# Halved pieces in the opening of a two-block kernel, fewer gate products, reordered value products, and early pieces at phase ends

## What was changed

In the opening the first four pieces are loaded, cast and subtracted in halves with counters of their own, the gains and the first two chunks of x are issued from ScalarE's queue instead of SyncE's, and the common constants and the other parameters come behind all first pieces. Three products on the cleared accumulator run on TensorE ahead of the first piece, and GpSimd adds to that accumulator only after them. The forget gate's weights are laid out so that high and low weights stand side by side in one load; there are two products per k-tile in place of three, and VectorE adds the two parts. The value products of the forgetting attention keep their number and are issued alternately for two heads. At the ends of some phases the next phase's pieces are cast and subtracted before or between the steps of the last unit's epilogue. Several waits on the last unit of a phase become waits on the unit whose tiles are read, and the chain of the forget gate on VectorE moves behind the first LRU and pooling steps.

```diff
-        wf_s = sb("w_f_split", [P, 2, KT, HEADS], F32R)
+        wf_s = sb("w_f_split", [P, 2 * KT * HEADS], F32R)
...
+        wf_parts = wf_s[:].rearrange("p (q a n) -> p a q n", q=4, a=2)
+        wf_high_part, wf_low_part = wf_parts[:, 0], wf_parts[:, 1]
+        w_f4 = w_f.rearrange("p (q r) n -> p q (r n)", q=4)
...
             if first:
                 for s in range(ph.ppu - 1):
                     first(ph, 0, 0, s)
-            if pending:
+            if first:
+                pending(lambda: first(ph, 0, 0, ph.ppu - 1))
+            elif pending:
                 pending()
-            if first:
-                first(ph, 0, 0, ph.ppu - 1)
...
-        def threaded(eng, pending, ph, piece, stages, started=0, once=None, begin=0):
+        def threaded(eng, pending, ph, piece, stages, started=0, once=None, begin=0, tail=None):
...
+                        elif s < ph.ppu and tail:
+                            tail(j + ahead - U)
...
-            def finish():
-                for step in stages(ph, last, U - 1):
+            def finish(between=None):
+                steps = stages(ph, last, U - 1)
+                for step in steps[:-1]:
                     step()
+                if between:
+                    between()
+                steps[-1]()
             return finish
...
-            sp.dma_start(par[:, 0:ng], A["params"][:, 0:ng]).then_inc(in_gain, 16)
+            p0 = BY["proj_0"]
+
+            def half_piece(j, s, half):
+                src, at = source(p0, 0, j, s), slot(p0, j, s)
+                dst = raw[:, at, :].rearrange("p (t n) -> p t n", t=4)
+                landed = raw_full[at] if half else in_half[2 * s + j]
+                sp.dma_start(dst[:, 2 * half:2 * half + 2, :], src[:, 2 * half:2 * half + 2, :]).then_inc(landed, 16)
+            for j in range(2):
+                half_piece(j, 0, 0)
+                half_piece(j, 0, 1)
...
                 sp.dma_start(tiles(G, k, n), x_v[:, k:k + n, :]).then_inc(in_x[c], 16)
-            first_piece(0, 0)
-            x_chunk(0, 0, 2)
-            x_chunk(1, 2, 2)
-            first_piece(1, 0)
-            for s in range(1, 4):
-                x_chunk(s + 1, 4 * s, 4)
-                if s == 3:
-                    sp.dma_start(common[:], A["common"]).then_inc(in_common, 16)
-                    sp.dma_start(par[:, ng:NPAR], A["params"][:, ng:NPAR]).then_inc(in_par, 16)
+            for half in range(2):
+                x_chunk(2 + half, 4 + 2 * half, 2)
+                half_piece(0, 1, half)
+            for half in range(2):
+                half_piece(1, 1, half)
+            for s in range(2, 4):
+                x_chunk(s + 2, 4 * s, 4)
                 for j in range(2):
                     first_piece(j, s)
+            sp.dma_start(common[:], A["common"]).then_inc(in_common, 16)
+            sp.dma_start(par[:, ng:NPAR], A["params"][:, ng:NPAR]).then_inc(in_par, 16)
...
-                pe.wait_ge(split_done, piece_no(ph, i, j, s) + 1 + RING)
+                halved = ph.name == "proj_0" and s < 2
+                if halved:
+                    pe.wait_ge(half_low, 2 * s + j + 1)
+                else:
+                    pe.wait_ge(split_done, piece_no(ph, i, j, s) + 1 + RING)
                 for k in range(4):
+                    if halved and k == 2:
+                        pe.wait_ge(split_done, 2 * s + j + 1 + RING)
                     if need_tile:
                         need_tile(s, j, k)
...
+            pe.wait_ge(acc_reset, 1)
+            for _ in range(3):
+                last = nc.tensor.matmul(pm[:, 3, :], sqacc[:, 0, 0:P], sqacc[:].rearrange("p o n -> p (o n)"),
+                                        start=True, stop=True)
+            last.then_inc(warmed, 1)
...
             pe.wait_ge(wf_low, 1)
             for k in range(KT):
-                nc.tensor.matmul(pm[0:HEADS, 0, 0:S], wf_s[:, 0, k, :], act_a[:, k, 0:S], start=(k == 0), stop=False)
-                nc.tensor.matmul(pm[0:HEADS, 0, 0:S], wf_s[:, 0, k, :], act_a[:, k, S:2 * S], start=False,
-                                 stop=False)
-                last = nc.tensor.matmul(pm[0:HEADS, 0, 0:S], wf_s[:, 1, k, :], act_a[:, k, 0:S], start=False,
-                                        stop=(k == KT - 1))
+                c = 8 * HEADS * (k // 4) + HEADS * (k % 4)
+                nc.tensor.matmul(pm[0:5 * HEADS, 0, 0:S], wf_s[:, c:c + 5 * HEADS], act_a[:, k, 0:S], start=(k == 0),
+                                 stop=(k == KT - 1), skip_group_check=True)
+                last = nc.tensor.matmul(pm[0:HEADS, 0, 0:S], wf_s[:, c:c + HEADS], act_a[:, k, S:2 * S], start=False,
+                                        stop=(k == KT - 1), skip_group_check=True)
             last.then_inc(f_logits, 1)
...
+                pe.wait_ge(epi_done, BY["proj_b"].unit0 + 2 + 5 + c // 2)
...
                 for e in range(2):
-                    qk = slice(HD * e, HD * e + HD)
-                    pt = flat3(G, 29)[:, e]
-                    nc.tensor.matmul(pm[qk, 0, 0:P], G[:, 22, qk], pt[:, 0:P], start=True, stop=True)
-                    nc.tensor.matmul(pm[qk, 0, P:S], G[:, 22, qk], pt[:, P:2 * P], start=True, stop=False)
-                    last = nc.tensor.matmul(pm[qk, 0, P:S], G[:, 22, P + HD * e:P + HD * e + HD], pt[:, 2 * P:3 * P],
-                                            start=False, stop=True)
+                    nc.tensor.matmul(pm[heads[e], 0, 0:P], G[:, 22, heads[e]], pt[:, e, 0:P], start=True, stop=True)
+                for e in range(2):
+                    nc.tensor.matmul(pm[heads[e], 0, P:S], G[:, 22, heads[e]], pt[:, e, P:2 * P], start=True,
+                                     stop=False)
+                for e in range(2):
+                    last = nc.tensor.matmul(pm[heads[e], 0, P:S], G[:, 22, P + HD * e:P + HD * e + HD],
+                                            pt[:, e, 2 * P:3 * P], start=False, stop=True)
                 last.then_inc(at_o, 1)
...
+                pe.wait_ge(epi_done, BY["stick"].unit0 + 5 + h // 2 + 2)
...
+            ng = COL["g_mlp"]
+            act.dma_start(par[:, 0:ng], A["params"][:, 0:ng]).then_inc(in_gain, 16)
+            for c in range(2):
+                act.dma_start(tiles(G, 2 * c, 2), x_v[:, 2 * c:2 * c + 2, :]).then_inc(in_x[c], 16)
             nc.scalar.preload_act_table(ACT.Square)
-            act.wait_ge(in_gain, 16)
             p0, pa = BY["proj_0"], BY["proj_a"]
-            piece(p0, 0, 0, 0)
+
+            def first_half(j, s):
+
+                at = slot(p0, j, s)
+                act.wait_ge(in_half[2 * s + j], 16)
+                nc.scalar.copy(wh[:, at, 0:2 * S], raw[:, at, 0:2 * S]).then_inc(half_high, 1)
+
+            def second_half(j, s):
+
+                at = slot(p0, j, s)
+                act.wait_ge(raw_full[at], 16)
+                nc.scalar.copy(wh[:, at, 2 * S:4 * S], raw[:, at, 2 * S:4 * S]).then_inc(high_ready, 1)
             for s in range(4):
-                if s:
+                if s < 2:
+                    first_half(0, s)
+                else:
                     piece(p0, 0, 0, s)
+                if s == 0:
+                    act.wait_ge(in_gain, 16)
                 for k in range(4 * s, 4 * s + 4):
-                    if k in (0, 2, 4, 8, 12):
-                        act.wait_ge(in_x[(0, 2, 4, 8, 12).index(k)], 16)
+                    if k in (2, 6):
+                        second_half(0, s)
+                    if k in X_CHUNKS:
+                        act.wait_ge(in_x[X_CHUNKS.index(k)], 16)
                     nc.scalar.activation(act_a[:, k, 0:S], G[:, k, :], ACT.Copy,
                                          scale=pcol("g_mix", k)).then_inc(hi0, 1)
-                piece(p0, 0, 1, s)
+                if s < 2:
+                    first_half(1, s)
+                    second_half(1, s)
+                else:
+                    piece(p0, 0, 1, s)
                 nc.scalar.activation(tiles(G, 16 + 4 * s, 4), tiles(G, 4 * s, 4), ACT.Square).then_inc(sq0_ready, 1)
             act.wait_ge(zeroed, 1)
-            act.wait_ge(in_par, 16)
...
+            act.wait_ge(in_par, 16)
             act.wait_ge(in_wf, 16)
-            nc.scalar.copy(wf_s[:, 0], w_f).then_inc(wf_high, 1)
+            nc.scalar.copy(wf_high_part, w_f4).then_inc(wf_high, 1)
             ended = []
             fill = fed(pend, [BY["proj_b"], BY["gates_a0"], BY["gates_a1"]], piece, epilogue, ended, BY["mix_a0"])
...
+                                     bias=pcol("lru_conv_b", c)).then_inc(lru_base, 1)
+            lru_first(0)
             act.wait_ge(f_biased, 1)
             link(nc.scalar.activation(G[0:HEADS, 30, :], PJ[0:HEADS, 32, :], ACT.Abs))
...
-                nc.scalar.activation(tile(G, 16), PJ[:, c, :], ACT.Identity, scale=pcol("lru_conv_w", 12 + c),
-                                     bias=pcol("lru_conv_b", c)).then_inc(lru_base, 1)
+                    lru_first(c)
...
```

(165 more changed lines are left out.)

2 lines of the change are left out of this document (removed).

## What the kernel has to compute

```python
def first_block(x, norm_mix_g, w_in, ...):
    xn = rms_norm(x, norm_mix_g[l])
    proj = xn @ w_in[l]
    xa, xpool, xsc, qkv, f_logit, gate_logits = jnp.split(proj, split_pts, axis=-1)
    y_a, y_b, y_c = rglru_branch(xa, ...), pool_branch(xpool, ...), shortconv_branch(xsc, ...)
    y_d = forgetting_attention(qkv, f_logit, f_bias, q_g, k_g)   # q.k + cumsum(log_sigmoid(f_logit + f_bias)), softmax, p @ v
    gates = jax.nn.sigmoid(gate_logits.reshape(b, s, N_BRANCH, d))
    merged = jnp.sum(gates * jnp.einsum('bskw,kwd->bskd', ys, w_branch[l]), axis=2)
    x = x + merged @ w_out[l]
    h = rms_norm(x, norm_mlp_g[l]) @ w_mlp_up[l]
    return x + jnp.square(jax.nn.relu(h)) @ w_mlp_down[l]

def second_block(x, p, ...):
    proj = rmsnorm(h, g_mix_pre) @ w_in
    ya = dilated_mixture_attention(qa, ka, va) @ w_branch_a
    yb = stick_breaking_attention(qb, kb, vb) @ w_branch_b
    h = h + rmsnorm((gate_a * ya + gate_b * yb) @ w_out, g_mix_post)
    up = causal_depthwise_conv_2(rmsnorm(h, g_ffn_pre) @ w_up, conv_w, conv_b)
    f = (jax.nn.gelu(gate_ff, approximate=True) * value) @ w_down
    h = h + rmsnorm(f, g_ffn_post)
    return h + jax.nn.sigmoid(h @ w_ple_gate) * (p @ w_ple_in)
```

## The kernel as it stood

| what | value |
|---|---|
| median of three runs | 2948.34 us (2947.45 to 2948.97) |
| profiled execution, its own time | 2947.66 us |
| its span | 2945.6 us |
| TensorE products (PE) | 2920.3 us busy, 99%, 17298 instructions |
| VectorE (DVE) | 1922.7 us, 65% |
| ScalarE (ACT) | 1511.9 us, 51% |
| GpSimd (POOL) | 235.2 us, 8% |
| DMA | 545.94 MB, mean 185 GB/s |

### Profiler output for the unedited kernel

The page is one execution under the profiler, slowest core; times in us unless marked ns, Lnnn a source line. Parts: engine busy times, 40 slices in busy tenths (PEclk is TensorE's granted clock), DMA queues, the critical chain, the costliest instruction groups (busy, mean ns, idle before and its releaser), DMA issues. The chain is left out here.

```text
span 2945.6 us, 48845 instructions
## 1 busy us (share of the span) xinstructions
PE 2920.3 (99%) x17298; PEld 2572.5 (87%) x17298; DVE 1922.7 (65%) x2200; ACT 1511.9 (51%) x1892; POOL 235.2 (8%) x199
## 2 busy tenths in 40 slices
PE   8999999999999999999999999999999999999999
PEld 7888898988888888888888888988888888888888
DVE  6596665656665656656656666655787567757775
ACT  5576654454544444444544446545665455545564
POOL 3010020102101010000200000001000000010021
PEclk9999999999999999999999999999999999999999
DMA  8666667666566566666565555656565666566555
GB/s 239 164 179 181 171 187 222 185 178 192 186 191 189 186 192 192 190 188 189 182 194 184 166 160 164 187 178 207 157 207 177 195 191 186 186 191 187 185 157 172
DMA packets 543782, 545.94 MB, mean 185 GB/s; under 512 B 17224, under 2 KB 542032, under 8 KB 543664
## 3 DMA queue, kind: packets, MB, share of 16 engines
q1 hardware_dynamic: 541184, 537.32, 59.5%
q0 software_dynamic: 2480, 7.10, 0.9%
HBM read 542.25 MB, written 2.11 MB: 185 GB/s over the span
## 5 line engine op out<-in xcount | busy, mean ns | idle before, releaser
L1579 DVE TENSOR_TENSOR w_low<-raw,w_high 128x1024 fp32r<-128x1024 f32 x1016 | 1265.3, 1259 | 788.8 <-ACT w_high L1046 783.9
L1046 ACT CAST w_high<-raw 128x1024 fp32r<-128x1024 f32 x1016 | 1054.5, 1050 | 999.9 <-PE ps_gemm L676 949.5
L671 PE MATMUL ps_gemm<-act_a,w_high 128*128 128x512 f32 x4448 | 1435.5, 395 | 13.8 <-DVE act_a L1784 10.0
L671 PE MATMUL ps_gemm<-act_b,w_high 128*128 128x512 f32 x3208 | 1044.8, 395 | 3.0 <-DVE w_low L1579 2.4
L676 PEld LDWEIGHTS ps_gemm<-act_a,w_low 128*128 128x128 f32 x4608 | 862.5, 188 | 152.4
L676 PE MATMUL ps_gemm<-act_a,w_low 128*128 128x256 f32 x4608 | 992.4, 279 | 0.0
L676 PE MATMUL ps_gemm<-act_b,w_low 128*128 128x256 f32 x3520 | 778.8, 279 | 0.0
L671 PEld LDWEIGHTS ps_gemm<-act_a,w_high 128*128 128x128 f32 x4448 | 713.9, 188 | 59.8 <-issue 12.9
L676 PEld LDWEIGHTS ps_gemm<-act_b,w_low 128*128 128x128 f32 x3520 | 652.4, 189 | 96.9
L671 PEld LDWEIGHTS ps_gemm<-act_b,w_high 128*128 128x128 f32 x3208 | 524.4, 188 | 46.4 <-issue 1.8
L1649 DVE TENSOR_TENSOR summ<-ps_gemm,bcopy 128x512 f32<-128x512 f32 x220 | 150.6, 684 | 8.5 <-ACT bcopy L1061 8.5
(11 more groups left out here) (281 smaller groups left out, 1210.8 us busy)
## 6 DMA issues: line engine op xcount, KB each, us to landing
raw<-in_w_in SPq DMA_DIRECT2D x352, 512.0 KB, 4.2
raw<-in_w_up SPq DMA_DIRECT2D x176, 512.0 KB, 3.5
raw<-in_w_mlp_up SPq DMA_DIRECT2D x128, 512.0 KB, 3.9
raw<-in_w_mlp_down SPq DMA_DIRECT2D x128, 512.0 KB, 3.5
raw<-in_w_down SPq DMA_DIRECT2D x88, 512.0 KB, 3.5
raw<-in_w_out SPq DMA_DIRECT2D x64, 512.0 KB, 4.8
raw<-in_w_branch SPq DMA_DIRECT2D x32, 512.0 KB, 4.3
raw<-in_w_ple_gate SPq DMA_DIRECT2D x32, 512.0 KB, 3.4
```

What stands on the lines that cost most here:

```text
L671: nc.tensor.matmul(ps[:, g, t, :], wh[:, at, o:o + P], x, start=first, stop=False, skip_group_check=True)
L1046: nc.scalar.copy(wh[:, at, :], raw[:, at, :]).then_inc(high_ready, 1)
L1579: nc.vector.tensor_tensor(wl[:, at, :], raw[:, at, :], wh[:, at, :].bitcast(F32), ALU.subtract).then_inc(split_done, 1)
```

## Forecast, written ahead of the run

TensorE, busy 2920.3 of 2945.6 us, was taken to set the time. Opening 4.5, gate logits 1.8 and waits 3.7 us sum to 10.0 us, from 2948.3 to 2938.3 us, range 2934.0 to 2943.5.

## Timing with the edit

The kernel needs nearly the same time, 0.46% less.

The changed kernel takes 2934.39 us (median of six, 2933.32 to 2935.23) beside 2947.09 us for the kernel before in the same comparison (median of six, 2946.61 to 2948.97): 12.7 us less, ratio 0.9954 with a 95% interval of 0.9944 to 0.9964. Some executions of either kernel show a mean granted clock of 0.999 and run some 1.6 us longer, so that the medians mix two kinds; where the clock stays at 1.000, as in both profiled executions, the spans are 2931.4 to 2932.0 us for the changed kernel (three executions) and 2944.6 to 2946.1 us for the kernel before (fourteen, recorded beside the experiments), 13.8 us apart in the medians.

The account below looks back on a forecast made before the run.

Parts of the forecast that it names:

- The opening: that an earlier start stays a lead: Opening up to the first products: first product 2.7 us earlier and slow stretch gone, 4.7 us together, counted as 4.5 us.
- The early products: 2.0 us: Opening: three products on the cleared accumulator put TensorE's slow first stretch, costing 2.0 us, into idle time.
- The gate logits: 1.8 us: Forget-gate logits, 16 rounds of three products: dropping one of three saves 0.113 us a round, 1.8 us.
- The value products: 0: Value products of the forgetting attention: same count and size, only another order, so 0 gained.
- The waits: 3.7 us of 6.0 us: TensorE's waits: 3.4 us for low halves, 1.3 us each before LRU and stick products; 3.7 of 6.0 us counted.
- The way to a slower kernel: Unit ends: VectorE delays low halves 0.3 us at each of some 40, giving 2951 us; chance of slower 0.03.

## Review

### Why the prediction was right in its direction and wrong in its terms

The main cause of the measured gain is that TensorE no longer waits for low halves, and in two places for gated sums, where one phase ends and the next begins. With the phase ends of before put back alone, the changed kernel took 2941.75 us instead of 2934.39 us, and its trace falls behind by 7.1 us at those ends; that is half of the 14.2 us between the profiled executions. The gains given below for the gate logits, the value products, the LRU and the stick products are read from the two traces aligned product by product; no run put those parts back alone.

- **The forecast** was 2938.3 us, 10.0 us less than before, from 4.5 us for the opening, 1.8 us for the gate logits and 3.7 us for waits. Measured were 2934.39 us, 12.7 us less. The direction was right. The sum was too small because its terms missed in opposite ways: the opening brought 1.9 us instead of 4.5 us, the waits 9.4 us instead of 3.7 us, and the value products, put at nothing, 1.1 us. That the sum came near the measured time is in part luck, as the errors offset each other.
- **The opening: that an earlier start stays a lead.** The prediction read the start well: first product at 6.0 us forecast, 6.50 us measured, 8.74 us before. The step that failed was taking only 0.2 us off for the way of x and the weights through ScalarE and VectorE. Product by product the lead reached 3.9 us at 13 us and fell back to 1.9 us by the end of the first phase. There VectorE sets the pace, and GpSimd's sums of squares (for the first normalisation) hold VectorE up: a multiply-subtract on x of 0.48 us takes up to 1.54 us beside a sum, a subtraction of 1.21 us up to 2.30 us. TensorE ran ahead of it and then waited 3.3 us. With seven of the eight sums left out, so that the first normalisation is over fewer features, the first phase closed 3.9 us earlier (29.64 instead of 33.57 us) and the kernel took 2930.44 us. With the opening of before put back it took 2936.34 us, 1.95 us more than the changed kernel. The Trainium skill, page "SBUF — State Buffer", section "Who interferes with whom", says that a VectorE instruction with two SBUF inputs contends with a GpSimd instruction that reads SBUF, and that such contention on the shared ports is an exclusive lock. The trace agrees: the longest multiply-subtract, 1.54 us, starts 0.05 us after a sum of 1.31 us and ends 0.28 us after it, and without the sums the longest takes 0.48 us.
- **The early products: 2.0 us.** They do remove the slow first pairs (0.63 us instead of 1.05 us and more). But without them the changed kernel took 2934.09 us, and its first phase closed only 0.66 us later, since TensorE had been going to wait for VectorE anyway. With seven of the eight sums left out, leaving the early products out as well cost 0.9 us by the times and 1.4 us by the traces, still under 2.0 us.
- **The gate logits: 1.8 us.** The lead grows by 1.8 us at that place, from 0.34 to 0.23 us a round. The wider weight load (40 columns instead of 8) cost nothing that shows: a product takes 276 to 281 ns, 276 to 280 ns before.
- **The value products: 0.** That step was wrong: with the same products in another order the lead grows by 0.27 us at each of four blocks, 1.1 us in all (1.07 us to 0.80 us a block). The two heads write different halves of the partitions and are now issued alternately, where it was three in a row for one head. The Trainium skill, page "TensorEngine Tiling (Array Packing)", section "Key Properties", says that different tiles can load weights and multiply in parallel; no run here shows whether this is the cause.
- **The waits: 3.7 us of 6.0 us.** Three errors lie in this term. It left 1.4 us of waits for gated sums out of the list, which ended at the same phase ends. It took a discount, where nearly all went: eight waits with 6.1 us listed (five for low halves, two for gated sums, one before the first products of the stick-breaking attention) disappeared. And it took the listed idle time for the price: those eight gave back 8.6 us (7.1 us at the phase ends, 1.5 us before the stick products), 0.3 us more for each. At the first block's merge, the end looked at closely, 1.26 us came back for 1.00 us listed: after the wait the first product starts 0.16 us later than the idle time says, and its group takes 0.80 us instead of 0.70 us. The opening with seven of the sums left out gives a like figure: of four waits three went, and 3.0 us of listed time with them, and 3.9 us came back. The LRU gave 0.8 us more.
- **The way to a slower kernel,** small delays from VectorE at some 40 unit ends, did not show (0.3 us at each of 40 would be 2950.3 us from the forecast, not the 2951 us stated): between 675 and 1770 us of the kernel before the lead does not change by more than 0.1 us, and from 1000 to 1500 us TensorE is busy for all 500 us in both kernels.

### What to carry to other kernels

On an engine that is 99% busy, price each wait by the distance between the products on either side of it, beside the same distance where nothing waits, and not by the idle time listed; here that was 0.3 us more for each wait. When a new order removes the cause of a wait, count the wait in full. An earlier start is a lead only if the engine that feeds the busiest one can keep it: look at what runs beside that feeder, and take away the neighbour before warming up the one that waits. Here the neighbour's sums were left out to see this; what it would give to move them elsewhere was not measured. Products of two heads that write different halves of the partitions are worth trying in turn even if their number stays.

### What the hardware showed that was not expected

Near the end, just after the last product stage has begun, TensorE's granted clock falls to half (1.2 GHz) in some executions and not in others. In the profile of the changed kernel with the old opening, by stretch (PE, PEld, DVE, ACT, POOL busy, granted clock, DMA share, GB/s):

```profile
2835.00:2840.00 5.00, 3.21 (x21) 2.85 (x21) 4.86 (x13) 2.90 (x6) 0.00 (x0) 0.92 0.31 100
```

and the same stretch of the changed kernel:

```profile
2835.00:2840.00 5.00, 3.23 (x19) 2.70 (x19) 4.72 (x12) 3.63 (x7) 0.00 (x0) 1.00 0.06 22
```

TensorE does the same ahead of it in both, with a wait of 1.8 us for the last rescaled activations that ends at 2838.58 us in the first and at 2837.00 us in the second. In the first, pairs of products then take 1.05 us instead of 0.63 us from 2839.43 to 2841.76 us, and product by product it loses 1.6 us there. The profiled executions with the old phase ends and with one sum lose the same 1.6 us. Half of the changed kernel's six executions show a mean clock of 0.999 and spans of 2932.9 to 2933.3 us, the others 1.000 and 2931.4 to 2932.0 us. That stage's wait is still there, and it was not tried whether removing it would also keep the clock up.
